# A decoder layer's tail: the gated embedding added on VectorE instead of GpSimd

## What was changed

The add moves from GpSimd's list to VectorE's, with the same waits and the same shape. The first half's add stands ahead of the second half's multiply, and the second half's add stands behind the final scaling of an older tile. In GpSimd's list the second root of a tile (zrs2) comes one step earlier.

```diff
@@ VectorE
+                def zadd(k):
+                    i, dh = k // 2, k % 2
+                    sl = slice(dh * 512, (dh + 1) * 512)
+                    dve.wait_ge(*z_mul.at(k))
+                    dve.wait_ge(*(z_h3d if i % 2 else z_h3).at(i // 2))
+                    dve.wait_ge(*z_sq.at(i))
+                    dve.tensor_tensor(xt[i][:, sl], xt[i][:, sl], sg[k % 4], ALU.add).then_inc(*z_add.do(k))
...
                     if 0 <= s - 1 < NT:
+                        zadd(2 * (s - 1))
                         zmul(2 * (s - 1) + 1)
                     if 0 <= s - 4 < NT:
                         zfin(s - 4)
+                    if 0 <= s - 1 < NT:
+                        zadd(2 * (s - 1) + 1)
@@ GpSimd
-                def zadd(k):
...
-                    pool.tensor_tensor(xt[i][:, sl], xt[i][:, sl], sg[k % 4], ALU.add).then_inc(*z_add.do(k))
...
                     if s < NT:
                         zrs(s)
-                    if 0 <= s - 2 < NT:
-                        zadd(2 * (s - 2))
-                        zadd(2 * (s - 2) + 1)
-                    if 0 <= s - 4 < NT:
-                        zrs2(s - 4)
+                    if 0 <= s - 3 < NT:
+                        zrs2(s - 3)
```

## The program it belongs to

```python
x = x + hierarchical_moe(h2, ...)                     # top-2 of 8 experts in one of 4 groups
gate = jax.nn.sigmoid(rmsnorm(x, g_ple[i]) @ w_ple_gate[i])
x = x + gate * (p[i] @ w_ple_proj[i])
return rmsnorm(x, g_final)
```

## The kernel as it stood

| | before |
|---|---|
| time, median of 3 (us) | 1481.36 (1478.96 to 1486.06) |
| time of the profiled execution (us) | 1481.79 |
| its span, slowest core (us) | 1480.2 |
| spans of the 8 cores (us) | 1449.1 to 1480.2 |
| busy over the span: PE, DVE, ACT, POOL (us) | 1086.2, 720.8, 656.5, 748.2 |
| GpSimd's add, line L1889, all 32 in the tail (us) | 52.1 busy |
| share of the chain that ended last in L1889 | 3% |

### Its profile

How to read it: one execution, slowest core, us unless ns; L and a number is a source line. 1 busy time by engine, 2 the same in 40 slices (tenths; PEclk the granted TensorE clock), 3 DMA queues, 4 the chain that set the end, 5 groups by cost and what they waited for, 6 DMA issues and landing times.

```text
span 1480.2 us, 26113 instructions; the slowest of 8 cores (1449.1 to 1480.2 us)
## 1 busy us (share of the span) xinstructions
PE 1086.2 (73%) x7785; PEld 709.7 (48%) x7882; DVE 720.8 (49%) x1195; ACT 656.5 (44%) x1073; POOL 748.2 (51%) x896
## 2 busy tenths in 40 slices
PE   1445557778889857447798989998889899494773
PEld 1222224445555534246565666666666576362331
DVE  1887788888888943372121212222212122025994
ACT  3665567777767741102223323333233233133763
POOL 3697654456775735514243443443334344113996
PEclk9766578899999986658899999999999999697996
DMA  9988999781748472484999898999989999947632
GB/s 192 177 137 117 141 140 140 139 116 64 114 116 131 94 127 93 103 259 74 203 198 214 177 222 165 207 196 214 190 211 160 225 186 186 216 159 276 223 133 100
DMA packets 71944, 241.86 MB, mean 163 GB/s; under 512 B 23673, under 2 KB 30585, under 8 KB 53632
## 3 DMA queue, kind: packets, MB, share of 16 engines
q0 software_dynamic: 46288, 135.65, 57.0%
q1 hardware_dynamic: 25520, 104.52, 21.6%
HBM read 423.35 MB, written 101.71 MB: 355 GB/s over the span
## 4 chain that ended last, share of the span: by engine, by line
PE 38%; DMA 20%; DVE 14%; issue 12%; POOL 8%; ACT 6%; DVEq 1%; SPq 0%; POOLq 0%; ACTq 0%
PE ps L769 15%; DMA sb_R<-h2scr,sb_R 9%; PE ps L786 6%; DMA sb_R<-wall,sb_R 5%; PE ps L487 4%; DMA h2scr<-sb_R 4%; POOL sb_R L1889 3%; DVE sb_R L1168 3%; PE ps L747 2%; PE ps L477 1%; DVE sb_R L1201 1%; ACT sb_R L1050 1%; PE ps L628 1%; ACT sb_R L1063 1%; POOL sb_R L1753 1%
## 5 line engine op out<-in xcount | busy, mean ns | idle before, releaser
L769 PE MATMUL ps<-sb_R 128*128 128x256 bf16 x3008 | 354.4, 277 | 21.6 <-DMA sb_R<-wall,sb_R 20.2
L769 PEld LDWEIGHTS ps<-sb_R 128*128 128x128 bf16 x3008 | 297.3, 99 | 78.0 <-issue 22.9
L1842 POOL DMA_INDIRECT yscr<-sb_R x94 | 95.0, 1011 | 350.7 <-DVE sb_R L1602 318.0
L1594 DVE TENSOR_TENSOR sb_R<-sb_R,ps 128x512 bf16<-128x512 f32 x94 | 64.7, 688 | 311.1 <-PE ps L769 291.3
L786 PE MATMUL ps<-sb_R 128*128 128x512 bf16 x705 | 172.1, 385 | 35.4 <-ACT sb_R L1063 30.9
L1602 DVE COPY sb_R<-ps 128x512 f32<-128x512 f32 x94 | 65.1, 692 | 221.2 <-PE ps L786 210.6
L1050 ACT COPY sb_R<-ps 128x1024 bf16<-128x1024 bf16 x94 | 91.0, 1015 | 165.3 <-PE ps L747 162.5
L1056 ACT ACTIVATE sb_R<-ps 128x512 f32<-128x512 f32 x94 | 56.2, 598 | 236.1 <-PE ps L769 227.2
L786 PEld LDWEIGHTS ps<-sb_R 128*128 128x128 bf16 x752 | 69.0, 99 | 125.8 <-issue 62.3
L1827 POOL DMA_INDIRECT sb_R<-h2scr,sb_R x94 | 98.0, 1042 | 57.0 <-issue 29.0
L477 PE MATMUL ps<-sb_R 128*128 128x128 bf16 x256 | 30.3, 292 | 110.6 <-DVE sb_R L1153 96.2
(11 more groups left out here) (250 smaller groups left out, 2225.2 us busy)
## 6 DMA issues: line engine op xcount, KB each, us to landing
sb_R<-wall POOLq DMA_DIRECT2D x66, 1024.0 KB
wbf<-wall POOLq DMA_DIRECT2D x30, 1024.0 KB, 33.5
sb_R<-wbf SPq DMA_DIRECT2D x30, 1024.0 KB
sb_R<-xin SPq DMA_DIRECT2D x48, 512.0 KB, 10.9
sb_R<-yscr SPq DMA_DIRECT2D x16, 1024.0 KB, 6.2
xscr<-sb_R SPq DMA_DIRECT2D x16, 512.0 KB
sb_R<-xscr SPq DMA_DIRECT2D x16, 512.0 KB, 6.2
out<-sb_R SPq DMA_DIRECT2D x16, 512.0 KB, 2.7
```

Of the source, the lines that this page charges most:

```text
L769: ins = pe.matmul(bank(b)[:, q * 256:(q + 1) * 256], lhsT=w_[:, c, f * P:(f + 1) * P], rhs=hTs[s % 2][:, c, :], start=(c == 0), stop=(c == 7))
L1842: pool.indirect_dma_start(y_d, bass.IndirectOffsetOnAxis(ap=didx[:, blk:blk + 1], axis=0), Yb[k % NY], None, bounds_check=breg(2 * T_OWN - ...
```

## Timing with the edit

Faster: a run takes 0.74% less time than it did.

The changed kernel takes 1472.8 us (median of 12 runs, 1468.69 to 1502.34), the kernel before 1481.18 us beside it (12 runs, 1477.6 to 1510.83). The ratio is 0.9926 with a 95% interval of 0.99 to 0.9953: about 0.7% faster. It is taken over the runs in which no die (four of the cores) ran at a lower clock than the other, and rows of a profiled execution in which one did are those of a core of the other die.

The account below looks back on a forecast made before the run. The prediction took VectorE to bound the steady tail, GpSimd nearly as full. Saving 1 to 3 us over some twelve tiles and 4 us in the drain, summed as 5 to 7 us, gave 1475.5 us, range 1469 to 1482 us.

Parts of the forecast that it names:

- 1.7 us per tile comes back: Steady tail: VectorE's two combining operations lose 0.85 us of contention each once GpSimd's adds go, 1.7 us per tile.
- The rival: Steady tail: combining operations stay at 2.1 us because arriving loads slow them; about 1493 us; slower by over 0.5%: chance 0.06.
- The adds cost 1.36 us per tile: Steady tail: two more VectorE instructions per tile, priced at 680 ns each like its multiply, about 1.36 us per tile.
- The predicted tile of 7.2 to 7.4 us: Steady tail: VectorE's 6.95 us of work per tile plus idle share and gaps; saves 1 to 3 us over some twelve tiles.
- VectorE sets the pace: Steady tail: VectorE, busy 56.85 of 59.67 us, sets the time per tile, with GpSimd nearly as full at 55.66 us.
- the forecast 4 us: Drain: last adds and roots no longer queue on GpSimd, so the last scaling starts earlier; 4 us saved.
- The case for slower: Tail: combining operations stay at 2.1 us, some 16 us more less 4 us in the drain, about 1493 us; chance 0.06.

## Afterwards

### Why the prediction was right, and where its sum was too small

In this part the tail of 16 tiles is cut by the starts of VectorE's first combining operation, which adds a tile's first expert result to the residual: the fill goes up to the sixth tile, the middle from there to the sixteenth (ten tiles), the drain from there to the end of the last final scaling.

**Main cause.** GpSimd's adds and those operations of VectorE that read two operands from on-chip memory ran one behind the other, and both lists were nearly full (66.1 and 64.3 of 69.6 us in the middle before). Without GpSimd's adds, VectorE's two combining operations of a tile take 1.28 and 1.29 us in the middle, against 2.10 and 1.94 us before: 14.8 us less over ten tiles. The adds, now on VectorE, cost 0.60 us each from start to start, 12.0 us over ten tiles. That leaves about 2.8 us, and VectorE idles about 1.3 us less; together they are most of the 4.4 us that the middle gained (65.26 us against 69.66). The experiment agrees: with the adds on VectorE and spare adds of the same shape put back on GpSimd the middle took 79.75 us, 14.5 us more than in the changed kernel. With memsets in place of the spare adds it took 65.28 us: a GpSimd operation that reads two operands blocks, one that only writes does not, and a merely busier GpSimd costs nothing there.

**"1.7 us per tile comes back" was right in kind, near in size.** I had read the longer combining operations as contention with GpSimd's adds. Over the middle they gave back 1.48 us per tile, and the spare adds cost 1.45 us per tile. The rival, that arriving loads had slowed these operations, falls: the loads are the same after.

**"The adds cost 1.36 us per tile" was the mis-sized term.** I took the duration of the nearest row, 0.68 us, for each of the two adds, summed durations to 6.95 us per tile for VectorE, and put idle time and gaps on top. The durations came out as summed (6.92 us). But in the trace after, back-to-back instructions of VectorE start 0.60 us apart where each lasts 0.68 us, so the two adds cost 1.20 us per tile and the whole list is shorter than the sum of its durations. The predicted tile of 7.2 to 7.4 us takes 6.61 us, against 7.31 us before; I had taken 7.46 us for before by counting about eight tiles into a stretch cut at arbitrary ends. (The run with spare adds lies 10.1 us above the kernel before, 79.75 against 69.66 us. That is not a price of VectorE's adds alone: in that run they take 1.22 us each, waiting where the combining operations waited before.)

**"VectorE sets the pace" was only half of it.** I took it for the engine that sets the steady tail's time. With the order of GpSimd's reciprocal roots changed alone, the combining operations fell to 1.44 and 1.37 us and VectorE stood idle for 12.3 of 70 us, but the ten tiles still took 69.9 us: GpSimd's list was as full as before (64.0 us), and the sigmoids that VectorE needs waited 18.5 us for GpSimd's adds. The change helped both engines at once. GpSimd now works 30 of 65 us in that stretch, and VectorE, at 63.15 of 65.30 us, does set the pace.

**The drain: the forecast 4 us were there, and 3.2 us more.** I expected 4 us because the last adds and the last roots would no longer queue on GpSimd. Behind the last multiply the time fell from 10.29 to 6.32 us, as forecast (three of the last four roots, not all four, stood behind the last adds). I left out the tiles ahead of it. There VectorE waited before for roots that stood behind adds in GpSimd's list, 2.76 and 2.38 us at a time, and the last multiply came 19.69 us after the last combination, now 16.50 us. With the adds moved for the last four tiles alone that part was 18.88 us, for the first twelve alone 16.90 us. So the gain there comes mainly from what the middle hands over; that this is the missing backlog on GpSimd fits the waits, but no run separates it.

**The earlier step for the second root.** It did nothing, and the forecast gave it no term. All adds on VectorE with the old order of the roots gave a tail of 116.81 us, against 116.72 us.

**The sum.** I forecast 5 to 7 us and 1475.5 us. The tail became 10.1 us shorter (the fill 1.5 us longer, the middle 4.4 us and the drain 7.2 us shorter); the median is 1472.8 us, inside the range of 1469 to 1482 us. Both terms were too small, the middle (1 to 3 us forecast) and the drain (4 us), and the longer fill, which I had not foreseen, hid a little of that. I gave the larger chance, 0.60, to a change within 0.5%; the ratio of 0.9926 (0.99 to 0.9953) belongs to the outcome that I gave 0.34. The case for slower, 1493 us if the combining operations stayed slow, did not come about; the run with spare adds, at 1498.27 us beside 1483.95 us, shows what VectorE's operations cost when they do wait.

**Open.** The fill. Where VectorE makes the early adds (and GpSimd no spare ones), it takes 26.6 to 27.0 us on some cores and 28.3 to 29.0 us on others of the same execution; before it was 26.1 to 27.2 us on all. No run here shows why, nor why a core or two have a drain of 24.3 to 24.6 us where the others have 22.8.

### What to carry to other kernels

When an operation of VectorE takes longer in one place than its twin of the same shape elsewhere (2.15 us against 1.28 us here), look at what GpSimd reads at that moment: the stretch is a price of GpSimd's work, and moving that work onto the fuller engine can shorten both. Price a moved instruction by the distance between starts in a full list, not by its recorded duration. Look at the drain apart from the steady part, since an operation at the head of an in-order list there delays everything that the last tiles still need.

### What the runs showed of the hardware

- GpSimd's add (two 128 x 512 float32 operands) takes 1.26 us undisturbed, VectorE's 0.68 us, or 0.60 us from start to start. The Trainium skill, "GPSIMD Engine Reference", section "Engine selection", puts GpSimd at about half of VectorE's speed for two inputs; the traces agree.
- The two engines do not share, they take turns for whole instructions. A combining operation of 1.28 us that met an add took 2.22 us, the scaling that was under way first kept its 1.28 us, and two spare adds took 3.86 us. The Trainium skill, "SBUF — State Buffer", section "SBUF: two separate sides", states an exclusive lock held for the whole instruction; this case's traces agree.
- VectorE's multiply with one operand from the accumulators stayed at 678 ns in the run with spare adds (15 of them lay wholly inside a spare add, at 673 to 680 ns), and with GpSimd writing without reading (memsets of 0.95 us) nothing on VectorE was longer. The same section limits the lock, for a VectorE operation with two SBUF inputs, to GpSimd operations that read SBUF; the run with memsets agrees.
- The small operations are held too. GpSimd's root step on 128 x 1 elements takes 0.55 us when it meets nothing, and up to 2.10 us beside VectorE's combining operations; the mean in the middle after the change was still 1.10 us. It no longer matters there, since GpSimd has time to spare.
